# Last two value weights loaded ahead of block 1's frames, ones-matmuls of blocks 0 and 1 placed one own unit and two value units later

**Profile.** How to read it: one execution, slowest core, us unless ns; L and a number is a source line. 1 busy time by engine, 2 the same in 40 slices (tenths; PEclk the granted TensorE clock), 3 DMA queues, 4 the chain that set the end, 5 groups by cost and what they waited for, 6 DMA issues and landing times.

```text
span 602.9 us, 10926 instructions; the slowest of 8 cores (599.3 to 602.9 us)
## 1 busy us (share of the span) xinstructions
PE 561.0 (93%) x4302; PEld 537.7 (89%) x4302; DVE 397.1 (66%) x728; ACT 290.7 (48%) x545; POOL 120.5 (20%) x87
## 2 busy tenths in 40 slices
PE   3889899999999999999998999969999999999983
PEld 2879899999999899888787888969999999999982
DVE  4897532432333627777868674777788988888875
ACT  6655234143142473478676667553344344444424
POOL 0434563120220422334525120000000000000002
PEclk9999899999999999999999999979999999999988
DMA  8944202202202011111310062564456556556502
GB/s 248 290 126 125 70 2 71 71 1 71 71 1 89 1 36 35 37 36 37 106 37 18 19 176 73 174 179 139 137 159 192 177 178 192 188 178 183 164 1 70
DMA packets 24242, 62.64 MB, mean 104 GB/s; under 512 B 1792, under 2 KB 12160, under 8 KB 23680
## 3 DMA queue, kind: packets, MB, share of 16 engines
q1 hardware_dynamic: 24192, 61.95, 34.4%
HBM read 56.67 MB, written 1.05 MB: 96 GB/s over the span
## 4 chain that ended last, share of the span: by engine, by line
PE 50%; DVE 24%; issue 7%; ACT 6%; POOL 2%; DVEq 0%; ACTq 0%; POOLq 0%
PE bank L1175 15%; PE bank L1244 15%; PE bank L1327 9%; DVE cv L1126 7%; DVE slot_k_lo L825 5%; DVE slot_v_lo L825 4%; DVE cv L1123 3%; PE bank L1317 3%; PE bank L1276 2%; PE bank L1318 2%; ACT slot_v_hi L603 2%; ACT slot_k_hi L603 2%; POOL x_sq L478 2%; DVE cv L1148 1%; DVE up L1115 1%
## 5 line engine op out<-in xcount | busy, mean ns | idle before, releaser
L674 ACT ACTIVATE prob<-bank,gate 128x258 f32<-128x258 f32 (+2 forms) x136 | 62.2, 468 | 44.3 <-PE bank L1318 31.2
L1327 PE MATMUL bank<-prob,V 128*65 128x258 f32 (+2 forms) x272 | 79.1, 374 | 1.7 <-ACT sums L687 1.7
L1244 PE MATMUL bank<-WV_hi,xT_hi 128*128 128x260 f32 x272 | 79.1, 291 | 1.3 <-POOL WV_lo L469 1.3
L1244 PE MATMUL bank<-WV_hi,xT_lo 128*128 128x260 f32 x272 | 77.7, 286 | 0.0
L1244 PE MATMUL bank<-WV_lo,xT_hi 128*128 128x260 f32 x272 | 77.5, 285 | 0.0
L1175 PE MATMUL bank<-xT_hi,WK_hi 128*128 128x256 f32 (+1 forms) x256 | 72.8, 284 | 0.0
L1175 PE MATMUL bank<-xT_lo,WK_hi 128*128 128x256 f32 (+1 forms) x256 | 72.3, 282 | 0.0
L1175 PE MATMUL bank<-xT_hi,WK_lo 128*128 128x256 f32 (+1 forms) x256 | 72.0, 281 | 0.0
L478 POOL TENSOR_TENSOR x_sq<-x_sq 128x1024 f32<-128x1024 f32 (+8 forms) x27 | 41.9, 1552 | 119.4 <-ACT x_sq L609 118.0
L1175 PE MATMUL bank<-xg_hi,slot_k_hi 128*128 128x258 f32 x176 | 51.7, 294 | 2.3 <-DVE h L1096 2.3
L1244 PEld LDWEIGHTS bank<-WV_hi,xT_hi 128*128 128x128 f32 x272 | 51.9, 191 | 1.7 <-POOL WV_lo L469 1.5
(11 more groups left out here) (205 smaller groups left out, 1709.5 us busy)
## 6 DMA issues: line engine op xcount, KB each, us to landing
raw_late<-in_w_gate SPq DMA_DIRECT2D x21, 512.0 KB, 3.6
raw_late<-in_w_value SPq DMA_DIRECT2D x21, 512.0 KB, 4.1
raw_late<-in_w_down SPq DMA_DIRECT2D x21, 512.0 KB, 3.7
x_raw<-in_xb SPq DMA_DIRECT2D x7, 1024.0 KB, 6.7
K<-K SPq DMA_DIRECT2D x8, 516.0 KB, 4.2
raw_late<-in_w_out SPq DMA_DIRECT2D x5, 512.0 KB, 7.6
raw_first<-in_w_v SPq DMA_DIRECT2D x3, 520.0 KB, 5.4
raw_first<-in_w_q SPq DMA_DIRECT2D x3, 512.0 KB, 11.5
```

The source lines that it names most:

```text
L674: nc.scalar.activation(prob[s % PROBS][:, c0:QN], score_ps[s % 3][:, c0:QN], ACT.Exp, scale=SCALE, bias=gate[:, n, h:h + 1]).then_inc(exp_ ...
L1244: mm = nc.tensor.matmul(v_ps[v % 4][:, 0:VH], xT.part(a)[:, k, f0:f0 + P], WV.part(c)[:, w0:w0 + VH], start=k == 0 and y == 0, stop=k == K ...
L1327: nc.tensor.matmul(o_ps[h % 2][0:VD, c0:QN], V32[:, n, h, :], prob[s % PROBS][:, c0:QN], start=n == 0, stop=True, skip_group_check=True).t ...
```

**Starting point.**

- time, median of 3 runs: 604.96 us (604.61 to 605.43)
- profiled execution: time / span of its slowest core: 604.74 us / 602.9 us
- spans of the 8 cores: 599.3 to 602.9 us
- mean granted TensorE clock of the cores: 0.981 to 0.991
- busy share PE / DVE / ACT / POOL: 93% / 66% / 48% / 20%

**Task.**

```python
def rmsnorm(x, g):
    xf = x.astype(jnp.float32)
    y = xf * lax.rsqrt(jnp.mean(xf * xf, axis=-1, keepdims=True) + EPS)
    return (y * g.astype(jnp.float32)).astype(x.dtype)
...
        z = rmsnorm(h, norm1_g[l]) @ w_in[l]
        q = z[..., :o_k].reshape(B, L, N_HEADS, HEAD_DIM)
        k = z[..., o_k:o_v].reshape(B, L, N_HEADS, HEAD_DIM)
        v = z[..., o_v:o_f].reshape(B, L, N_HEADS, HEAD_DIM)
        f_logit = z[..., o_f:o_p] + b_f[l]
        u = z[..., o_p:]
        a = forgetting_attention(q, k, v, f_logit).reshape(B, L, ATTN_WIDTH)
        p = multiscale_pool(u, w_pool[l], pool_scale[l])
        h = h + jnp.concatenate([a, p], axis=-1) @ w_out[l]
```

**Modification.** In the load order, block 1's frames move behind the value weights 2 and 3. In `values`, `stats` of the next block follows the second unit of the block's last tile but one: in block 0 that is the fourth value unit instead of the second, in the other blocks, of two tiles, the place is the old one. `stats` of block 0 follows the eighth own unit instead of the seventh.

```diff
             load_x(0)
-            for i in range(AT["u", 3], AT["v", 2]):
+            for i in range(AT["u", 3], FIRST):
                 load_weights(i)
-            load_x(1)
-            for i in range(AT["v", 2], FIRST):
-                load_weights(i)
-            for b in range(2, BLOCKS):
+            for b in range(1, BLOCKS):
                 load_x(b)
...
                     mm.then_inc(v_done, 1)
-                    if b + 1 < BLOCKS and (t, e) == (block_tiles(b)[0], 1):
+                    if b + 1 < BLOCKS and (t, e) == (block_tiles(b)[-2], 1):
                         stats(block_cols(b + 1)[1], b + 2)
...
                 if u == 2:
                     stats(UN, 0)
-                if u == OWN_UNITS - 2:
+                if u == OWN_UNITS - 1:
                     stats(block_cols(0)[1], 1)
```

**Predicted.** TensorE was taken as the bound. Waits of 1.9 + 1.7 - 1.3 - 2.0 = +0.3 us and 1.5 us of clock gained made -1.2 us, taken as -1.4 for the slowest core: 603.6 us, range 601.8 to 605.8.

**Outcome.** The edit hardly moved the run time (+0.32%).

| | before | after |
|---|---|---|
| time, median of 20 runs | 605.12 us | 606.84 us |
| ratio, 95% interval | | 1.0032 (1.0023 to 1.0041), slower |
| profiled execution: time / span of its slowest core | 604.74 / 602.9 us | 607.56 / 605.3 us |
| spans of the 8 cores | 599.3 to 602.9 us | 600.8 to 605.3 us |

A forecast was written before the change was run, and what follows sets the result against it.

The forecast's parts named there:

- 0.3 us of added waits: Up to the end of block 0's value units: 1.9 and 1.7 us of waits added, 1.3 and 2.0 us gone.
- -1.2 us with the clock: On the profiled core: +0.3 us of waits less 1.5 us for a clock that mostly stays up.
- The wait on the adds of block 1 goes: Block 1's ones-matmuls, two units (5.8 us) later, no longer wait 2.0 us for the adds on GpSimd.
- A wait on a bank comes: Third tile's values, behind block 1's ones-matmuls, need a bank ScalarE empties only after the root: 1.7 us of wait added.
- The second key unit waits for its low weights: VectorE's WK_lo slides by 2.05 us; the second key unit starts 1.9 us later, 0.4 us of ones-matmuls included.
- so the 1.3 us wait on WV_lo goes: After the first value unit: its awaited value weights land before block 1's x, so 1.3 us of wait are gained.
- what VectorE's late chain does next: VectorE behind block 0's later ones-matmuls: WK_lo slides by 2.05 us, delaying the second key unit; no later operation was followed.
- the new, more spread waits mostly keep it up: The clock, 0.69 over 65 to 70 us before, mostly no longer falls: 1.5 us gained.
- its way to the other side: Clock falls all the same, after the gap at 35.6 to 38.7 or the wait near 68 us: 605.3 us.
- a second fall: Within the way to the other side, the clock falls twice: 606.5 us; slower by over 0.2% had chance 0.12.

**Why the prediction was wrong.**

It forecast 603.6 us, 1.4 us less than before. Measured were 606.84 us, ratio 1.0032 (1.0023 to 1.0041), outside its range of 601.8 to 605.8 us.

The main cause is the move of block 0's ones-matmuls from in front of the last own unit to behind it. That move alone makes the kernel slower by a factor of 1.0046 (1.0028 to 1.0064); with it taken back and the other two moves kept, the ratio is 1.0001 (0.9984 to 1.0018). The load order alone gives 1.0002 and the move of block 1's ones-matmuls alone 0.9995, both within their uncertainty of none. The forecast's sum had 0.3 us of added waits and -1.2 us with the clock; from the last own unit to the first key matmul of block 1 the kernel got 3.1 us longer on the mean of the 8 cores (37.6 to 40.7), and its time 1.9 us.

Step by step:

- **The wait on the adds of block 1 goes.** Forecast 2.0 us gained; the wait was 0.7 to 2.0 us on seven cores and is gone on all 8. Right.
- **A wait on a bank comes.** Forecast 1.7 us, because ScalarE empties the banks only behind the root; measured 1.6 us on seven cores and 2.5 us on the eighth. Right.
- **The second key unit waits for its low weights.** Forecast 1.9 us in all; measured 1.5 us of wait and 0.3 us of ones-matmuls where the clock stays up. Right.
- **Failed: "so the 1.3 us wait on WV_lo goes".** GpSimd's low part of a value weight is no longer waited for, but VectorE's low part of another one is. On the mean of the 8 cores the two waits together were 1.4 us before (1.1 for GpSimd's, 0.3 for VectorE's) and 1.5 us after. The load order alone, without the other two moves, gave 1.7 us for VectorE's: GpSimd's first split started at 49.9 us instead of 53.3, and VectorE's last split for the first value unit, which had ended at 52.7 before (medians of the cores), now met it and ended at 56.8. So the 1.3 us were not gained.
- **Failed: what VectorE's late chain does next.** The forecast saw VectorE's operations slide by 2.05 us and stopped at the second key unit. Counted from the start of the last own unit they slid by 2.2 us where the clock stayed up and by 3.7 us where that unit ran at the lower clock, on five of 8 cores. The chain goes on: the low part of value weight 1 slides too, into the time in which GpSimd splits value weights 2 and 3. There VectorE's split takes 3.17 us instead of 1.23 on core 3, and the first value unit waits 0.2 to 2.7 us for VectorE, 1.5 us in the median. Not all of that is the slide's: with the ones-matmuls of block 0 put back and the rest as changed it waits 0.0 to 2.8 us, 0.5 in the median, and with that move alone 0.0 to 2.6, 2.2 in the median. Making one VectorE split ahead of the delayed operations, with everything else as changed, brought the ratio from 1.0032 down to 1.0015 (1.0004 to 1.0025), and from 40.4 to 38.8 us the stage from the last own unit to the first key matmul of block 1.
- **Failed: "the new, more spread waits mostly keep it up".** The forecast booked 1.5 us of gain for a clock that no longer falls. The old place had split the gap ahead of the last own unit into 1.3 and 1.1 us, with 0.7 us of matmuls between; the new one leaves 3.1 us in one piece on most cores. The fall came at 39 us instead of 65: it appears in 38.7 to 43.5 us on 5 of 8 cores (one before), and behind the wait on value weight 1 on three. In sum the mean clock of 35 to 80 us went from 0.965 to 0.950, a loss of 0.7 us and not a gain of 1.5. The forecast named the fall as its way to the other side, at 605.3 us, or 606.5 with a second fall (at its own 1.5 us a fall, 606.8), and gave it too small a chance.

What the move of block 0's ones-matmuls adds can be read against the kernel that has only this move taken back. Its stage is 37.0 us on the mean of the cores, that of the whole change 40.7. Of these 3.7 us, 1.5 are the wait for the second key weight, 0.4 the longer wait for value weight 1, 0.3 the ones-matmuls, and about 1.3 the clock (0.980 against 0.950 over 45 us); 0.2 are not accounted for.

Per stretch of the stage, as medians of the cores: from the last own unit to the first key matmul 3.15 us before and 4.9 after; from there to the first value matmul 12.0 and 15.6; from there to block 1's keys 22.5 and 20.5. The last term is what the change was good for, 2.0 us; the first two take 5.3. (Medians of parts don't add up to the median of the whole, which grew by 2.6.)

The Trainium skill, SBUF — State Buffer, section "SBUF: two separate sides", says that VectorE operations with two SBUF inputs and GpSimd operations that read SBUF lock each other out for whole instructions. The traces agree: in the kernel after, on core 3, VectorE's 128x128 multiply lasts from 53.05 to 55.56 us, just past the end of GpSimd's split at 55.42, and on core 6 before, ahead of GpSimd's splits, it takes 0.28 us.

The Trainium skill, TensorE: Matmul & The Clock Gate, section "What's actually happening", says that the engine's clock is halved or freed by how busy it has lately been. The traces agree, the granted clock falling to 0.5 behind some gaps and staying at 1.00 in 38.7 to 43.5 us on all 8 cores when the gap there is filled with 20 matmuls. Which of two equal gaps is followed by a fall, they don't let one foretell: behind the 3.1 us gap it fell on core 6 of the kernel after and not on core 5.

**What to carry to other kernels.**

An instruction that stands inside another wait is free twice over: it costs nothing, and whatever waits for its result starts early. Before moving one behind the unit that ends the wait, follow the in-order engine behind it to the end of its slide, and ask at every operation what else now runs at the same time; here the first operation that slid cost TensorE 1.5 us, and a later one 0.4 us more on the mean of the cores (1.0 in the median) than in the kernel without the slide. Ask the same of a load that comes earlier: the engine that it feeds starts earlier too, and a wait can change its name without getting shorter. And count a clock that falls behind waits as a cost that moves with them, not as one that goes with the old waits.

**What the runs showed of the hardware.**

- **How a gap and the clock go together.** In the kernels that keep the old place, with two pauses of at most 1.7 us around the ones-matmuls, 11 of 32 core profiles had a lowered clock in 38.7 to 43.5 us (before, put back, load order alone, block 1's part alone). With the new place and one pause of 2.1 to 3.3 us it was 19 of 24 (whole change, move alone, split made earlier); the five that kept it had paused 2.1 to 3.1 us, the others 2.8 to 3.3 us, so the pause alone doesn't decide. With the pause filled by 20 matmuls whose result nobody reads it was 0 of 8. In the kernel after, a core with a fall there reached its first key matmul 1.5 us later (4.9 us behind the start of the last own unit instead of 3.4); with the one split made earlier three cores took 5.9 to 6.1 us.
- **The lock works both ways.** With block 0's ones-matmuls put back to their old place and the rest as changed, on core 3, VectorE's low part of value weight 1 (WV_lo) started at 50.87 and took its normal 1.23 us, and it was GpSimd's split, from 51.00, that took 3.40 instead of 2.45 us:

```profile
50.87 1.23 DVE L822 TENSOR_TENSOR WV_lo<-raw_first,WV_hi 128x1040 fp32r<-128x1040 f32 x1
```

```profile
51.00 3.40 POOL L466 TENSOR_TENSOR WV_lo<-raw_first,WV_hi 128x1040 fp32r<-128x1040 f32 x1 [14.41 <-ACT WV_hi L600]
```

Here VectorE started 0.13 us ahead, and this core did not wait for VectorE's value weight at all; the other seven waited 0.2 to 2.8 us.

- **The wait comes in steps.** Count, per core, how many of VectorE's multiplies and value weight splits ahead of the first value unit were stretched beyond 2 us next to a split of GpSimd. In 56 core profiles (all kernels but the one with the split made earlier) TensorE's wait for VectorE's value weight was 0.0 us with none stretched (15 profiles), 0.0 to 0.6 with one (16), and 2.1 to 2.8 with two (25).
